# A 31-tap convolution as one product and one sum per channel tile, with its norm moved ahead of the attention

### What does this kernel compute?

```python
def causal_depthwise_conv(x, w, b):          # w: (31, 512), one filter per channel
    k = w.shape[0]
    out = lax.conv_general_dilated(
        x, w[:, None, :].astype(x.dtype), window_strides=(1,), padding=((k - 1, 0),),
        dimension_numbers=('NWC', 'WIO', 'NWC'), feature_group_count=x.shape[-1])
    return out + b.astype(x.dtype)

def hybrid_mixer(...):
    ...
    q = (rms_norm_2(q_a, g_q_a) @ w_q_b).reshape(b, s, MLA_HEADS, QK_NOPE_DIM + QK_ROPE_DIM)
    kv = (rms_norm_2(kv_a, g_kv_a) @ w_kv_b).reshape(b, s, MLA_HEADS, QK_NOPE_DIM + V_HEAD_DIM)
    ...
    attn = causal_mla_attention(q_nope, q_rope, k_nope, k_rope, v)      # 8 heads
    a, gate = jnp.split(conv_in, 2, axis=-1)
    c = a * jax.nn.sigmoid(gate)
    c = causal_depthwise_conv(c, conv_w, conv_b)
    c = jax.nn.silu(layer_norm(c, conv_ln_g, conv_ln_b))
    return jnp.concatenate([attn, c], axis=-1) @ w_o
```

### Which lines change?

The taps of a channel tile become one `tensor_tensor` over an overlapping view of the padded input (66 windows of 31 elements, times the 31 weights), one `tensor_reduce` over the 31, and one addition of the bias. GpSimd's taps go. The four tiles are computed one after the other at four places ahead of the attention. The norm's two mean products, its root, scale and Silu, and the split into high and low halves move ahead of the first head, on all engines. The output products begin with the convolution's four tiles, then take three of the attention's; the value product of the last head comes behind them, and the fourth tile last.

```diff
-            g.wait_ge(s_cpad, 2)
-            for j in range(2):
-                for t in range(POOL_TAPS):
...
@@ ScalarE
+            act.wait_ge(s_lnx, 1)
+            f(csq, cacc, ACT.Square).then_inc(s_lnsq, 1)
             for t in (2, 3):
                 full(act, f"v2{t}")
                 f(v2[:, t, :], ps[:, V2BANK[t], :], ACT.Copy).then_inc(s_v2b, 1)
+            act.wait_ge(s_lnv, 1)
+            f(lnroot, lnvar, ACT.Sqrt).then_inc(s_lnr, 1)
             for i in range(2):
                 full(act, f"qT{i}")
...
             mid_hi(1)
+            act.wait_ge(s_lnc, 1)
+            for j in range(4):
+                f(cacc[:, j, :], cacc[:, j, :], ACT.Silu, scale=col("conv_ln_g_2", j),
+                  bias=col("conv_ln_b_2", j)).then_inc(s_silu, 1)
+            act.wait_ge(s_silu, 4)
+            f(mxh[:, 4:8, 0:OWN], cacc[:, :, H:C], ACT.Copy).then_inc(s_mh2, 1)
+            f(mxh[:, 4:8, OWN:C], cacc[:, :, 0:H], ACT.Copy).then_inc(s_mh2, 1)
...
-            f(tok[0:C, 11:12], ssw[:, 0:1], ACT.Silu)
...
-            f(tok[0:C, 7:8], ssw[:, 0:1], ACT.Sqrt)
@@ TensorE
             for i in range(2):
                 fill(f"qb{i}", ...)
+            pe.wait_ge(s_cv, CONV // P)
+            pe.wait_ge(s_kr, 1)
+            for j in range(4):
+                ins = mm(ps[:, 5, LN], mean512, cacc[:, j, :], start=(j == 0), stop=(j == 3), skip_group_check=True)
+            fill("lnm", ins)
             pe.wait_ge(s_kn, 4)
             value(2)
             pe.wait_ge(s_kn, 6)
             value(3)
+            pe.wait_ge(s_lnsq, 1)
+            for j in range(4):
+                ins = mm(ps[:, 5, LN], mean512, csq[:, j, :], start=(j == 0), stop=(j == 3), skip_group_check=True)
+            fill("lnv", ins)
...
-            values(7)
...
             for i in range(4):
                 wo.append(mid_weights(cols_of(0, 256)))
-                by_token(ps[0:C, 4 + i, 0:256], mixer, wo[i], range(3), True, False)
-            pe.wait_ge(s_ml2, 4)
+                by_token(ps[0:C, 4 + i, 0:256], mixer, wo[i], range(4, 8), True, False)
+            pe.wait_ge(s_ml2, 5)
             for i in range(4):
-                by_token(ps[0:C, 4 + i, 0:256], mixer, wo[i], [3], False, False)
+                by_token(ps[0:C, 4 + i, 0:256], mixer, wo[i], range(3), False, False)
+            values(7)
             pe.wait_ge(s_ml2, 6)
             for i in (2, 0, 1, 3):
-                fill(f"mix{i}", by_token(ps[0:C, 4 + i, 0:256], mixer, wo[i], range(4, 8), False, True))
+                fill(f"mix{i}", by_token(ps[0:C, 4 + i, 0:256], mixer, wo[i], [3], False, True))
@@ VectorE
+            def conv(j):
+
+                dve.wait_ge(s_cpad, 2 * (j // 2) + 2)
+                dve.wait_ge(s_cpz, 1)
+                first, w = cpad[:, j, 0:1], col("conv_w_2", j)
+                windows = bass.AP(first.tensor, first.offset, [first.ap[0], [1, NQ], [1, CW]])
+                weights = bass.AP(w.tensor, w.offset, [w.ap[0], [0, NQ], [4, CW]])
+                link(v.tensor_tensor(taps, windows, weights, ALU.mult))
+                link(v.tensor_reduce(cacc[:, j, C0:C], taps, mybir.AxisListType.X, ALU.add))
+                v.tensor_scalar(cacc[:, j, C0:C], cacc[:, j, C0:C], col("conv_b_2", j), None, ALU.add).then_inc(s_cv, 1)
...
             latents(0)
-            conv(12)
+            conv(0)
             mid_lo(1)
             latents(1)
-            conv(11)
             gated_value(1)
-            conv(6)
             norm(16, 256, 3)
-            conv(5)
+            conv(1)
             mid_lo(1)
-            conv(5)
...
-            conv(26)
+            conv(2)
+            conv(3)
             dve.wait_ge(s_ss, 3)
             tok_variance(384, 2, 1)
-            conv(4)
             tok_rstd(1).then_inc(s_rst, 1)
-            conv(6)
...
-            conv(6)
             full(dve, "krrot")
...
+            full(dve, "lnm")
+            v.tensor_tensor(cacc, cacc, ps[:, 5, LN].unsqueeze(1).broadcast_to([P, 4, C]), ALU.subtract).then_inc(s_lnx, 1)
...
+            full(dve, "lnv")
+            v.tensor_scalar(lnvar, ps[:, 5, LN], EPS, None, ALU.add).then_inc(s_lnv, 1)
             dve.wait_ge(s_kr, 1)
             for h in (4, 5):
                 v.tensor_copy(Kt[HD:C, h, :], kr[HD:C, :]).then_inc(s_kta, 1)
-            conv(8)
+            dve.wait_ge(s_lnr, 1)
+            link(v.reciprocal(lnr, lnroot))
...
+            v.tensor_tensor(cacc, cacc, lnr.unsqueeze(1).broadcast_to([P, 4, C]), ALU.mult).then_inc(s_lnc, 1)
```

More of the change, by code:

```diff
@@ L38 @@
 ND = (NJ + 3) // 4
-DVE_CONV = 3
 RAWS = 3
@@ L281, in build @@
         csq, mean512 = cpad, wpt[:, 0, :]
-        pacc, ptmp = wpt[:, 1:3, 0:NQ], wpt[:, 3, 0:NQ]
+        taps = A[:, 26 * T:26 * T + NQ * CW].rearrange("p (n t) -> p n t", n=NQ)
+        LN = slice(384, 384 + C)
         lnvar, lnroot, lnr, lnt = (at_tile(5.25, 4, C)[:, i] for i in range(4))
@@ L369, in build @@
                  "qa0", "qa1",
-                 "kn0", "kn1", "qaT", "krrot", "kn2", "kn3", "v20", "v21", "qb0", "qb1", "v22", "v23", "qT0", "qT1", "e0",
-                 "e1", "lnm", "lnv", "mix2", "mix0", "mix1", "mix3", "hT0", "hT1"]
+                 "kn0", "kn1", "qaT", "krrot", "kn2", "kn3", "v20", "v21", "qb0", "qb1", "lnm", "v22", "v23", "lnv",
+                 "qT0", "qT1", "e0", "e1", "mix2", "mix0", "mix1", "mix3", "hT0", "hT1"]
         for c in range(NG + 1):
@@ L389, in build @@
         ROWBANK = ((0, 1), (4, 5))
-        POOL_TAPS = 6
         POOL_LO = 14
@@ L461, in build @@
         s_sig, s_c, s_cpad, s_cpz, s_cv = (sem("s_sig"), sem("s_c"), sem("s_cpad"), sem("s_cpz"), sem("s_cv"))
-        s_cvp, s_e, s_qnh, s_qnl, s_kn = (sem("s_cvp"), sem("s_e"), sem("s_qnh"), sem("s_qnl"), sem("s_kn"))
+        s_e, s_qnh, s_qnl, s_kn = (sem("s_e"), sem("s_qnh"), sem("s_qnl"), sem("s_kn"))
         s_kr, s_kt, s_kta, s_v2, s_v2b = (sem("s_kr"), sem("s_kt"), sem("s_kta"), sem("s_v2"), sem("s_v2b"))
@@ L1066, in _ @@
                     extra_squares(h - 5)
-            act.wait_ge(s_lnx, 1)
-            f(csq, cacc, ACT.Square).then_inc(s_lnsq, 1)
+            evac(7)
             f(tok[0:C, 10:11], ssw[:, 0:1], ACT.Sqrt)
-            evac(7)
-            act.wait_ge(s_lnv, 1)
-            f(lnroot, lnvar, ACT.Sqrt).then_inc(s_lnr, 1)
             tok_root()
-            f(tok[0:C, 11:12], ssw[:, 0:1], ACT.Silu)
             out_pair(3)
[L1077 to L1084, removed]
-            f(tok[0:C, 7:8], ssw[:, 0:1], ACT.Sqrt)
             for i in range(2):
@@ L1645, in scores @@
                     pe.wait_ge(s_qT, 1)
+                if h == 1:
+                    pe.wait_ge(s_lnv, 1)
                 elif h == 4:
@@ L1662, in values @@
                 if h % 2 == 0 and h >= 4:
-                    pe.wait_ge(s_ml2, h // 2 - 1)
+                    pe.wait_ge(s_ml2, h // 2 + 1)
                 if h == 2:
@@ L1693, in _ @@
                 turn_probs(h)
[L1694 to L1705, removed]
-            values(7)
             mixer = [(mxh[:, k, :], mxl[:, k, :]) for k in range(KD)]
             pe.wait_ge(s_msk2, 8)
-            pe.wait_ge(s_pc2, 8)
+            pe.wait_ge(s_pc2, 7)
             wo = []
-            pe.wait_ge(s_ml2, 3)
+            pe.wait_ge(s_ml2, 2)
             for i in range(4):
                 wo.append(mid_weights(cols_of(0, 256)))
-                by_token(ps[0:C, 4 + i, 0:256], mixer, wo[i], range(3), True, False)
-            pe.wait_ge(s_ml2, 4)
+                by_token(ps[0:C, 4 + i, 0:256], mixer, wo[i], range(4, 8), True, False)
+            pe.wait_ge(s_ml2, 5)
             for i in range(4):
-                by_token(ps[0:C, 4 + i, 0:256], mixer, wo[i], [3], False, False)
+                by_token(ps[0:C, 4 + i, 0:256], mixer, wo[i], range(3), False, False)
+            values(7)
             pe.wait_ge(s_ml2, 6)
             for i in (2, 0, 1, 3):
-                fill(f"mix{i}", by_token(ps[0:C, 4 + i, 0:256], mixer, wo[i], range(4, 8), False, True))
+                fill(f"mix{i}", by_token(ps[0:C, 4 + i, 0:256], mixer, wo[i], [3], False, True))
             keep_warm(4)
@@ L2259, in _ @@
                                        ALU.mult).then_inc(s_kvn, 1)
-            full(dve, "kr")
-            v.tensor_tensor(kr[HD:C, :], ps[HD:C, 2, :], rB[HD:C, :], ALU.mult).then_inc(s_kra, 1)
             for i in range(2):
@@ L2264, in _ @@
                 v.tensor_tensor(kvl[:, i, :], kva[:, i, :], kvh[:, i, :].bitcast(F32), ALU.subtract).then_inc(s_hl, 1)
-            conv(26)
+            full(dve, "kr")
+            v.tensor_tensor(kr[HD:C, :], ps[HD:C, 2, :], rB[HD:C, :], ALU.mult).then_inc(s_kra, 1)
+            conv(2)
+            conv(3)
             dve.wait_ge(s_ss, 3)
             tok_variance(384, 2, 1)
-            conv(4)
             tok_rstd(1).then_inc(s_rst, 1)
-            conv(6)
             for i in range(3):
@@ L2292, in _ @@
                 v.tensor_tensor(pTl[:, k, :], pTf[:, k, :], pTh[:, k, :].bitcast(F32), ALU.subtract).then_inc(s_pTl, 1)
```

(28 more changed lines are left out.)

### What does the profiler show before the change?

How to read it: one execution, slowest core, us unless ns; L and a number is a source line. 1 busy time by engine, 2 the same in 40 slices (tenths; PEclk the granted TensorE clock), 3 DMA queues, 4 the chain that set the end, 5 groups by cost and what they waited for, 6 DMA issues and landing times.

```text
span 547.4 us, 6828 instructions; the slowest of 8 cores (535.2 to 547.4 us)
## 1 busy us (share of the span) xinstructions
PE 487.1 (89%) x2503; PEld 328.5 (60%) x2503; DVE 368.2 (67%) x841; ACT 227.6 (42%) x400; POOL 122.5 (22%) x117
## 2 busy tenths in 40 slices
PE   0699989999989999779999999595759999999995
PEld 0356656578868885346888897463428834455332
DVE  1655886599759977995487678998994454333233
ACT  4134334532333235984257363365555242121123
POOL 0000000000000353199870028633560000000000
PEclk9989999997999999898999999887885999999999
DMA  8999830222221332000622127914947499999800
GB/s 236 337 332 278 247 124 1 78 78 77 78 77 48 126 96 78 1 2 0 230 78 78 32 89 220 328 46 149 332 168 254 170 290 348 338 346 344 298 1 19
DMA packets 12209, 88.28 MB, mean 161 GB/s; under 512 B 1472, under 2 KB 2256, under 8 KB 5008
## 3 DMA queue, kind: packets, MB, share of 16 engines
q1 hardware_dynamic: 11616, 86.11, 46.8%
q0 software_dynamic: 560, 1.74, 1.3%
HBM read 87.58 MB, written 0.26 MB: 160 GB/s over the span
## 4 chain that ended last, share of the span: by engine, by line
PE 73%; DVE 16%; ACT 4%; DMA 4%; issue 2%; SPq 0%; DVEq 0%
PE ps L1735 12%; PE ps L1163 10%; PE ps L1164 10%; PE ps L1165 10%; DVE A L2220 5%; PE ps L1250 2%; DMA raw<-in_stream_dram 2%; PE ps L1741 2%; PE ps L1226 2%; PE ps L1333 2%; DMA R<-in_xT_dram 2%; PE ps L1501 2%; PE ps L1190 2%; DVE A L2324 2%; PE ps L1503 2%
## 5 line engine op out<-in xcount | busy, mean ns | idle before, releaser
L1163 PE MATMUL ps<-Bh,whi 128*128 128x512 f32 (+1 forms) x176 | 73.9, 420 | 0.0
L1164 PE MATMUL ps<-Bl,whi 128*128 128x512 f32 (+1 forms) x176 | 70.5, 401 | 0.0
L1165 PE MATMUL ps<-Bh,wlo 128*128 128x512 f32 (+1 forms) x176 | 70.4, 400 | 0.0
L754 ACT ACTIVATE whi<-raw 128x2048 fp32r<-128x2048 f32 (+3 forms) x19 | 34.0, 1791 | 48.2 <-DMA raw<-in_stream_dram 48.2
L633 POOL COPY A<-A 128x1 f32<-128x1 f32 x4 | 2.7, 667 | 184.8 <-ACT A L869 167.6
L1163 PEld LDWEIGHTS ps<-Bh,whi 128*128 128x128 f32 (+1 forms) x176 | 34.0, 193 | 14.2 <-issue 7.5
L1828 DVE TENSOR_TENSOR wlo<-raw,whi 128x2048 fp32r<-128x2048 f32 (+3 forms) x18 | 38.3, 2127 | 2.8 <-ACT whi L754 2.8
L2220 DVE SCALAR_TENSOR_TENSOR A<-A,vec 128x66 f32<-128x66 f32 x108 | 39.9, 435 | 0.0
L1165 PEld LDWEIGHTS ps<-Bh,wlo 128*128 128x128 f32 (+1 forms) x176 | 34.1, 193 | 7.7
L1164 PEld LDWEIGHTS ps<-Bl,whi 128*128 128x128 f32 (+1 forms) x176 | 34.1, 194 | 7.6 <-issue 1.0
L1163 PE MATMUL ps<-Ar,whi 128*128 128x512 f32 x72 | 30.7, 426 | 6.1 <-DVE Ar L2264 5.4
(11 more groups left out here) (374 smaller groups left out, 1098.1 us busy)
## 6 DMA issues: line engine op xcount, KB each, us to landing
raw<-in_stream_dram SPq DMA_DIRECT2D x21, 1024.0 KB, 5.9
A<-in_stream_dram SPq DMA_DIRECT2D x6, 2048.0 KB, 24.5
A<-in_stream_dram SPq DMA_DIRECT2D x10, 1024.0 KB, 14.9
rawt<-in_stream_dram SPq DMA_DIRECT2D x5, 2048.0 KB, 20.7
Rf<-in_stream_dram SPq DMA_DIRECT2D x3, 2048.0 KB, 22.1
A<-in_gate_dram SPq DMA_DIRECT2D x4, 1024.0 KB, 7.5
Bhf<-in_stream_dram SPq DMA_DIRECT2D x2, 2048.0 KB, 23.0
Blf<-in_stream_dram SPq DMA_DIRECT2D x2, 2048.0 KB, 19.9
```

The source lines that it names most:

```text
L754: f(whi[:, w % HIS, 0:k * nn], raw[:, (w + 2) % RAWS, 0:k * nn], ACT.Copy).then_inc(s_hi, 1)
L1163: mm(dst, wh, xh, start=start, stop=False)
L1164: mm(dst, wh, xl, start=False, stop=False)
L1165: return mm(dst, wl, xh, start=False, stop=stop)
```

### What were the times without the change?

| | |
|---|---|
| median of three runs | 556.91 us (554.24 to 602.1) |
| the profiled execution's own time | 549.16 us |
| its span on the slowest core | 547.4 us (the eight: 535.2 to 547.4) |
| mean granted TensorE clock of that core | 0.939 |

### What did the forecast say?

Between 325 and 434 us TensorE was taken to wait for VectorE's products and the weights' low halves. Gains of 4 + 1.7 + 8 us less 6, near 8 us, gave 548.5 us, range 540 to 557.

### Did it help?

New time over old: 1.0283, so slower.

| | before | after |
|---|---|---|
| median | 555.58 us (552.5 to 602.1) | 568.88 us (567.9 to 569.96) |
| ratio | 1 | 1.0283, 95% interval 1.0224 to 1.0341 |
| the profiled execution | 549.16 us, span 547.4 | 567.9 us, span 566.1 |

What follows compares the result with a forecast made beforehand.

Steps and rivals of the forecast that it cites:

- the size of the product: Convolution on VectorE: product of 2046 elements 2.28 us, sum the same; 4.5 us a tile, 18 in all against 24.
- The rotation was to end 4 us earlier: Ahead of the attention: with six taps gone, the rotation slips between two GpSimd subtractions and ends about 4 us earlier.
- The first exponential was to come 1 to 3 us later: Start of the attention: norm work moved ahead puts the first exponential, at 383.44 us before, 1 to 3 us later.
- 6 us less what is covered: Norm ahead of the attention: mean products, root, Silu and table loads cost about 6 us, some covered by TensorE's extra products.
- The attention and the outputs were to give back 8 and 1.7 us: Attention: taps, a mean product, a blocked scaling and a wait go, 8 us net; after it, mean product and wait, 1.7.
- The tail was to follow unchanged: After the output products: the tail was to follow with no change.
- The rival: Tables and Silu delay attention 8 us, GpSimd blocks scalings and big products: 561 us; no own chance, over 2% slower 0.07.

Runs made afterwards that it cites:

- both repairs: The changed kernel with conv weights side by side and the last value product ahead of the attention's half of the output products; ratio 0.9998 to the kernel before.

### Why was the prediction wrong?

It forecast 548.5 us, slightly faster; measured were 568.9, a ratio of 1.028 to the kernel before. The main cause is one operation: the product of the convolution took 3.9 us a tile instead of 2.3, because it read its weights 16 bytes apart.

**The step that failed: the size of the product.** The prediction said that a product of 2046 elements would take what a subtraction of 2048 takes, 2.28 us, and so 18 us of convolution instead of 24. The product took 3.90 us with GpSimd idle, then 3.99, 6.08 and 3.81, the 6.08 with some 2.3 us of waiting for a subtraction of GpSimd in it. With the sum of 2.28 us, which was forecast rightly, and a bias addition of 0.26 that the forecast left out, an undisturbed tile took 6.45 us and four 25.8, more than the 24 at which the prediction put the taps. The diff shows what differs from the subtraction: the weights of a channel were read four columns, 16 bytes, apart. With the weights side by side, and nothing else changed, the product took 2.29 us, and the kernel's ratio fell from 1.028 to 1.012. This is 10.9 of the 15.5 us by which the stretch behind the first block grew on the mean of the cores (241.6, then 230.7, before 226.1 us). With the convolution's new form alone in the kernel before, laying the weights side by side took the ratio from 1.019 to 0.995. The Trainium skill, Advanced Engine Details and Errata, section SBUF Cachelines, says: "Need at least two hits on a cacheline to absorb SRAM access latency", with lines of 16 bytes. By that rule, reading every fourth float32 touches each line once, and the traces agree: 3.90 us apart, 2.29 side by side. Distances between these two were not run.

**The rotation was to end 4 us earlier.** Counted from the first low half of the second block's weights, on the mean of the cores, it ended at 54.0 us before and at 62.3 after, 8.3 later. With the weights side by side it ended at 52.7, 1.3 earlier and not 4. Its last operation did start 3.8 us earlier (49.5 instead of 53.3), so what was said of the taps that go held, with the wrong product in it. But it did not slip in between two of GpSimd's subtractions: that last addition took 3.15 us instead of 0.68, in the changed kernel as with the weights side by side, because a subtraction of GpSimd had just begun. In the trace after:

```profile
382.02 2.67 POOL L712 TENSOR_TENSOR wlo<-raw,whi 128x1152 fp32r<-128x1152 f32 x1 [17.13 <-ACT whi L748]
...
382.08 3.17 DVE L2231 TENSOR_TENSOR A<-M,A 32x512 f32<-32x512 f32 x1
```

A piece that is too long by 1.6 us also falls differently against GpSimd: one bias addition of 66 elements took 4.37 us because it met a subtraction of GpSimd; with the weights side by side it took 0.26 on seven of the eight cores. The page SBUF — State Buffer of the Trainium skill, section SBUF: two separate sides, calls the port pair of the two engines "an exclusive lock, not a bandwidth split"; the 4.37 us, which end with GpSimd's subtraction, agree.

**The first exponential was to come 1 to 3 us later.** It came 15.3 us later. The convolution alone, with the norm left in its old place, made 11.5 of them; with the weights side by side as well, it made 0.9. The norm ahead of the attention makes 4.4 (68.5 us with it, 64.1 without, both with weights side by side). So 6 us less what is covered was about the right size for the norm, and the miss is the convolution's.

**The attention and the outputs were to give back 8 and 1.7 us.** They gave 2.4. Here the prediction left out a transfer: the post-norm's gain is loaded into the place of the value tiles once the last value product is done, and the change to the output products puts that product behind 84 of the 96 output products. VectorE then waited 4.6 us for the transfer on the core of the page, and 2.6 to 5.5 on the eight. With that product ahead of the attention's half, the stretch fell by 4.3 us on the four cores read. With the weights side by side as well it was 45.4 us against 51.6 before; 6.2 of the 9.7 us. One term of the 8 us was also misread: the prediction counted four scalings of a head that GpSimd delays and let one of them go. There were three (2.6, 3.9 and 4.0 us instead of 0.48), and after the change there are three again (3.9, 4.0 and 3.6): the first is free and the sixth is newly delayed. What went in its place was a group of four taps that GpSimd had held for some 4 us. Before:

```profile
403.90 4.95 DVE L2220 SCALAR_TENSOR_TENSOR A<-A,vec 128x66 f32<-128x66 f32 x4
```

After:

```profile
419.63 3.60 DVE L2282 TENSOR_SCALAR A<-A,tok 96x512 f32<-96x512 f32 x1
```

**The tail was to follow unchanged.** It took 110.2 us instead of 107.8. The first 16 gate products took 4.80 to 6.31 us on the eight cores instead of 3.65. On the slowest core the granted clock in the 8 us ahead of them was 0.70 of full speed, between its two levels of 1.2 and 2.4 GHz, where TensorE was busy for 2.49 us, and 1.00 before the change, where it was busy for 6.70 us. On another core of the changed kernel it was 1.00 ahead of them, with TensorE busy for 4.15 us, and had a mean of 0.68 within them. Among the experiments the tail took from 106.8 us (the value product moved, four cores) to 110.7 (the other order on VectorE, with 117 us on two cores), and it was 110.2 again with both repairs, so what of it is the change's stays open.

**The rival** gave 561 us, by the tables and Silu ahead of the attention and by blocked operations. Its sign was right, its mechanism was not the main one.

What the order of work was worth was tested too: with the fourth low half of the weights ahead of the second tile and the query norm's root ahead of the fourth, ScalarE's wait for the variance fell from 10.7 to 8.1 us and the ratio stayed at 1.028.

### What carries over to other kernels?

Before a per-element price is taken over from another operation of the same size, look at the innermost step of every operand: float32 values 16 bytes apart made a product 1.7 times as long, and laying them side by side on the host cost nothing. When a product is moved back in the order, list what waits for its completion, transfers into its operands' place among them. And a long wait in a trace is no promise: shortening one of 8 and one of 10 us by reordering gained nothing, as the same engine's work was still ahead of what the rest waits for. An operation that should slip in between two of another engine's has to be checked at its end, and not at its start.

### What was not expected of the hardware?

A float32 `tensor_tensor` on VectorE with one operand read four columns (16 bytes) apart ran at 3.90 us for 2046 elements, 1.9 ns each; side by side at 2.29 us, 1.1 ns. Overlapping windows (each element read up to 31 times) and a repeated weight vector cost nothing over a plain subtraction. A sum of 2046 elements to 66 took 2.28 to 2.29 us in every kernel, also while GpSimd subtracted (350.22 to 352.51 us beside 348.39 to 352.40), whereas the product of two operands in SBUF waited or made GpSimd wait: GpSimd's subtraction of 1024 elements took 4.01 us where it met the second product, and 2.40 where it did not, with the weights side by side.
